# Attention of the second block: key and value columns projected once, the keys copied across partitions by DMA

### What does this kernel compute?

```python
for l in range(DEPTH):                                  # DEPTH = 2
    h = rms_norm_2(x, norm_mix_pre[l])
    a_q, a_kv, a_gate, d_q, d_kv, b_in, c_in = jnp.split(h @ w_in[l], splits, axis=-1)
    qa = a_q.reshape(bsz, seq, NSA_KV, NSA_R, HEAD_DIM)             # 2 groups x 4 heads x 64
    kv = a_kv.reshape(bsz, seq, 3, 2, NSA_KV, HEAD_DIM)
    ...
    o_cmp, p_cmp = nsa_compressed_attention(qa, k_cmp, v_cmp)
    qa_rot = apply_rope(qa, cos, sin)
    o_slc = nsa_selected_attention(qa_rot, apply_rope(kv[:, :, 1, 0], cos, sin), kv[:, :, 1, 1], sel)
    o_win = banded_attention(qa_rot, apply_rope(kv[:, :, 2, 0], cos, sin), kv[:, :, 2, 1], NSA_WINDOW, None)
    o_a = ga[:, :, 0] * o_cmp + ga[:, :, 1] * o_slc + ga[:, :, 2] * o_win
    ...
    qd = apply_rope(d_q.reshape(bsz, seq, SWA_KV, SWA_R, HEAD_DIM), cos, sin)
    kvd = d_kv.reshape(bsz, seq, 2, SWA_KV, HEAD_DIM)
    o_d = banded_attention(qd, apply_rope(kvd[:, :, 0], cos, sin), kvd[:, :, 1], SWA_WINDOW, swa_sinks[l])
```

### What was edited?

Seven tiles are projected per group. KSW holds the selected keys in partitions 0 to 63 and the window keys in 64 to 127; KVD holds the SWA keys in the lower and the SWA values in the upper half. VSW is as before, in the second step now; the third step is KVD alone. After the rotation a DMA copies the keys to the other half of the partitions (two for KSW, into another place of the tile of rotated keys; one for KVD), and TensorE waits for these copies ahead of the third round and of the first SWA round. The rotation of KVD covers 64 partitions.

```diff
-QA0, QA1, KS, KW, VSW, KD, VD, QD0, QD1 = range(9)
-NT = 9
-STEPS = ((QA0, QA1), (KS, KW), (VSW, KD, VD), (QD0, QD1))
-HALVES = {KS: (KV_A + 256,) * 2, KW: (KV_A + 512,) * 2, VSW: (KV_A + 384, KV_A + 640),
-          KD: (KV_D,) * 2, VD: (KV_D + 128,) * 2}
+QA0, QA1, KSW, VSW, KVD, QD0, QD1 = range(7)
+NT = 7
+STEPS = ((QA0, QA1), (KSW, VSW), (KVD,), (QD0, QD1))
+HALVES = {KSW: (KV_A + 256, KV_A + 512), VSW: (KV_A + 384, KV_A + 640), KVD: (KV_D, KV_D + 128)}
...
-    BANK_OF = {QA0: 4, QA1: 5, KS: 0, KW: 1, VSW: 3, KD: 6, VD: 7, QD0: 6, QD1: 7}
-    ROPED = (QA0, QA1, KS, KW, KD, QD0, QD1)
+    BANK_OF = {QA0: 4, QA1: 5, KSW: 0, VSW: 1, KVD: 6, QD0: 6, QD1: 7}
+
+    ROPED = (QA0, QA1, KSW, KVD, QD0, QD1)
+    NROPED, FLIPS = len(ROPED), 3
+    R_KSW, R_KWS, R_KD, R_QD = 2, 3, 4, 5
+    PLACE = (0, 1, R_KSW, R_KD, R_QD, R_QD + 1)
+    ROWS = [64 if t == KVD else P for t in ROPED]
     CMP, SLC, WIN, SWA = range(4)
+
+    def swapped(g, i):
+
+        of = [16 * (ROWS[x] // 32) if x % 3 == i % 3 else 0 for x in range(NROPED)]
+        return g * sum(of) + sum(of[:i + 1])
+
+    def keys_of(br, a):
+
+        at = {SLC: (R_KSW, R_KWS), WIN: (R_KWS, R_KSW), SWA: (R_KD, R_KD)}[br][a]
+        return roped[64 * a:64 * a + 64, at, :]
...
-                    for block_of in range(4):
+                    for block_of in range(ROWS[i] // 32):
                         to, at = 32 * block_of, 32 * (block_of ^ 1)
-                        sp.dma_start(roped[to:to + 32, i, :], raw[at:at + 32, t, :]).then_inc(swap_landed[i % 3], 16)
+                        sp.dma_start(roped[to:to + 32, PLACE[i], :], raw[at:at + 32, t, :]).then_inc(swap_landed[i % 3], 16)
+
+            def flip_keys(g, t):
+
+                sp.wait_ge(rotated, g * NROPED + (ROPED.index(t) + 1))
+                if t == KSW:
+                    for to, at in ((0, 64), (64, 0)):
+                        sp.dma_start(roped[to:to + 64, R_KWS, :], roped[at:at + 64, R_KSW, :]).then_inc(flipped, 16)
+                else:
+                    sp.dma_start(roped[64:P, R_KD, :], roped[0:64, R_KD, :]).then_inc(flipped, 16)
...
                     swap_halves(g, j)
+                    if j == 1:
+                        flip_keys(g, KSW)
+                    if j == 3:
+                        flip_keys(g, KVD)
...
-                    if j == 3:
-                        pe.wait_ge(copied, g * NT + (KD if t == QD0 else VD) + 1)
+                    if t == QD0:
+                        pe.wait_ge(copied, g * NT + KVD + 1)
...
-                        if t < 2:
-                            pe.wait_ge(copied, g * NT + (KW if t == 0 else VSW) + 1)
+                        if t == 0:
+                            pe.wait_ge(copied, g * NT + VSW + 1)
                         if t == 2:
-                            pe.wait_ge(rotated, g * 7 + 4)
+                            pe.wait_ge(rotated, g * NROPED + 3)
+                            pe.wait_ge(flipped, 16 * (g * FLIPS + 2))
                             pe.wait_ge(v_ready, g * 2 + 2)
                         if t == NSA_ROUNDS:
-                            pe.wait_ge(rotated, g * 7 + 7)
+                            pe.wait_ge(rotated, g * NROPED + NROPED)
+                            pe.wait_ge(flipped, 16 * (g * FLIPS + FLIPS))
...
-                                        k = roped[h, {SLC: 2, WIN: 3, SWA: 4}[br], k0 + part * n:k0 + (part + 1) * n]
+                                        k = keys_of(br, a)[:, k0 + part * n:k0 + (part + 1) * n]
...
-                for i in range(4):
+                for i in range(3):
                     rotate(i)
...
                     if t in (1, 4, 5):
-                        rotate({1: 4, 4: 5, 5: 6}[t])
+                        rotate({1: 3, 4: 4, 5: 5}[t])
```

More of the change, by code:

```diff
@@ L2373, in attend @@
         CONSTS = 16 * 8
-        SWAP = 16 * 4
+        flipped = sems[50]
         FIRST = (16 * DMAS[0], 16 * DMAS[1])
@@ L2389, in swap_halves @@
                         continue
-                    n = g * 7 + i
+                    n = g * NROPED + i
                     if i == 0:
@@ L2394, in swap_halves @@
                     if n >= 3:
-                        m = n - 3
-                        done = sum(1 for x in range(m + 1) if x % 7 % 3 == m % 7 % 3)
-                        sp.wait_ge(swap_landed[m % 7 % 3], SWAP * done)
+                        sp.wait_ge(swap_landed[i % 3], swapped((n - 3) // NROPED, (n - 3) % NROPED))
                     sp.wait_ge(copied, g * NT + (t + 1))
-                    for block_of in range(4):
+                    for block_of in range(ROWS[i] // 32):
                         to, at = 32 * block_of, 32 * (block_of ^ 1)
-                        sp.dma_start(roped[to:to + 32, i, :], raw[at:at + 32, t, :]).then_inc(swap_landed[i % 3], 16)
+                        sp.dma_start(roped[to:to + 32, PLACE[i], :], raw[at:at + 32, t, :]).then_inc(swap_landed[i % 3], 16)
[6 more added lines that the diff above has]
+                    sp.dma_start(roped[64:P, R_KD, :], roped[0:64, R_KD, :]).then_inc(flipped, 16)
             sp.dma_start(gate_w[:, :, :], layer_columns(w_in, layer, GATE_A, 24)).then_inc(gate_w_loaded, 16)
@@ L2431, in _ @@
                 for i, t in enumerate(ROPED):
-                    n = g * 7 + i
+                    n, rows = g * NROPED + i, slice(0, ROWS[i])
                     pool.wait_ge(copied, g * NT + (t + 1))
@@ L2435, in _ @@
                         pool.wait_ge(rotated, n - 1)
-                    nc.gpsimd.tensor_tensor(cross[:, n % 2, :], raw[:, t, :], rope[:, 0, :], ALU.mult).then_inc(turned_with_cos, 1)
+                    nc.gpsimd.tensor_tensor(cross[rows, n % 2, :], raw[rows, t, :], rope[rows, 0, :], ALU.mult).then_inc(turned_with_cos, 1)
             ahead.fold(pool, 0)
@@ L2465, in turn_values @@
             def turn_values(g):
-                for i, t in enumerate((VSW, VD)):
+                for i, t in enumerate((VSW, KVD)):
                     pe.wait_ge(copied, g * NT + (t + 1))
@@ L2556, in _ @@
                                     else:
-                                        q = roped[h, (5 if br == SWA else 0) + pr, q_at]
-                                        k = roped[h, {SLC: 2, WIN: 3, SWA: 4}[br], k0 + part * n:k0 + (part + 1) * n]
+                                        q = roped[h, (R_QD if br == SWA else 0) + pr, q_at]
+                                        k = keys_of(br, a)[:, k0 + part * n:k0 + (part + 1) * n]
                                     at = i * w + part * n
@@ L2601, in _ @@
                                 for j in range(nk):
-                                    v_at = 64 if br == WIN else 0
+                                    v_at = 0 if br == SLC else 64
                                     for a in range(2):
@@ L2727, in rotate @@
                 def rotate(i):
[L2728 to L2734, removed]
-                for i in range(4):
+                    n, rows = g * NROPED + i, slice(0, ROWS[i])
+                    to = roped[rows, PLACE[i], :]
+                    dve.wait_ge(swap_landed[i % 3], swapped(g, i))
+                    nc.vector.tensor_tensor(to, to, rope[rows, 1, :], ALU.mult).then_inc(crossed, 1)
+                    dve.wait_ge(crossed, n + 1)
+                    dve.wait_ge(turned_with_cos, n + 1)
+                    nc.vector.tensor_tensor(to, to, cross[rows, n % 2, :], ALU.add).then_inc(rotated, 1)
+                for i in range(3):
                     rotate(i)
```

### What does the profiler show before the change?

One profiled execution on the slowest core, in us unless ns is written; L12 is line 12 of the kernel. 1 busy time (PEld: TensorE's weight loads), 2 busy tenths in 40 slices (PEclk: granted clock), 3 DMA queues, 4 the chain that ended last, 5 costly groups with the idle time before them and its releaser, 6 DMA issues. The chain is left out here.

```text
span 4380.4 us, 51708 instructions
## 1 busy us (share of the span) xinstructions
PE 4137.6 (94%) x18773; PEld 2959.1 (68%) x18773; DVE 2080.1 (47%) x3617; ACT 907.9 (21%) x1785; POOL 1110.7 (25%) x862
## 2 busy tenths in 40 slices
PE   7998989998999899999989998999899899989998
PEld 3446958885666478874578644888645686448886
DVE  2556543322343343322467624775324676247753
ACT  2332211000233211002340101222123401012211
POOL 0003414441100044430026200544300262005443
PEclk9998999998999899999999999999899999999998
DMA  6210123324342033234123222232351132222322
GB/s 219 68 47 34 58 57 87 86 82 147 116 121 77 24 87 86 84 100 97 37 52 88 80 68 67 77 86 82 90 99 37 50 88 80 69 67 77 86 82 72
DMA packets 621530, 351.72 MB, mean 80 GB/s; under 512 B 68194, under 2 KB 591395, under 8 KB 621388
## 3 DMA queue, kind: packets, MB, share of 16 engines
q1 hardware_dynamic: 608236, 329.79, 27.8%
q10 hardware_dynamic: 13152, 20.02, 1.3%
HBM read 340.28 MB, written 2.13 MB: 78 GB/s over the span
## 5 line engine op out<-in xcount | busy, mean ns | idle before, releaser
L754 PE MATMUL psum<-h_normed,weight_slot 128*128 128x256 f32 x2816 | 646.4, 383 | 22.8 <-DVE h_normed L512 14.8
L754 PEld LDWEIGHTS psum<-h_normed,weight_slot 128*128 128x128 f32 x2816 | 540.6, 192 | 104.8 <-issue 28.6
L754 PE MATMUL psum<-sums_in,weight_slot 128*128 128x256 f32 x2112 | 485.1, 379 | 7.1 <-DVE sums_in L788 4.0
L754 PEld LDWEIGHTS psum<-sums_in,weight_slot 128*128 128x128 f32 x2112 | 400.8, 190 | 63.7 <-issue 4.7
L722 POOL TENSOR_TENSOR weight_slot<-weight_slot 128x512 f32<-128x512 f32 (+1 forms) x136 | 178.4, 1312 | 976.9 <-DMA weight_slot<-in_w_ffn_in 433.1
L817 DVE COPY work<-psum 128x256 f32<-128x256 f32 x136 | 57.4, 422 | 680.0 <-PE psum L754 590.6
L3388 DVE SCALAR_TENSOR_TENSOR u<-raw,vectors,u 128x511 f32<-128x511 f32 (+1 forms) x176 | 217.6, 1256 | 94.0 <-ACT u L3367 81.1
L2460 PE MATMUL psum<-h_normed,weight_slot 128*128 128x512 f32 x576 | 254.8, 600 | 1.0 <-ACT raw L2643 1.0
L754 PE MATMUL psum<-sums_hidden,weight_slot 128*128 128x256 f32 x1056 | 243.6, 379 | 0.0
L1092 PE MATMUL psum<-h_normed,weight_slot 128*128 128x512 f32 x512 | 233.0, 611 | 1.6 <-PEq L202 1.6
L2857 PE MATMUL psum<-sums_of_h,weight_slot 128*128 128x256 f32 x1024 | 226.2, 379 | 0.0
(11 more groups left out here) (468 smaller groups left out, 6373.9 us busy)
## 6 DMA issues: line engine op xcount, KB each, us to landing
weight_slot<-in_w_ffn_in SPq DMA_DIRECT2D x88, 512.0 KB, 5.0
weight_slot<-in_ffn_w_up SPq DMA_DIRECT2D x88, 512.0 KB, 4.7
weight_slot<-in_w_gate SPq DMA_DIRECT2D x64, 512.0 KB, 5.0
weight_slot<-in_w_in SPq DMA_DIRECT2D x40, 512.0 KB, 5.1
weight_slot<-in_dsw_w_in SPq DMA_DIRECT2D x36, 512.0 KB, 6.6
weight_slot<-in_gdn_w_in SPq DMA_DIRECT2D x32, 512.0 KB, 15.9
weight_slot<-in_w_ffn_out SPq DMA_DIRECT2D x64, 256.0 KB, 3.5
tile_ahead<-in_w_ada SPq DMA_DIRECT2D x16, 1024.0 KB, 6.9
```

Source lines behind the costliest of these rows:

```text
L754: last = nc.tensor.matmul(c.ps[:, 4 * bank + r // 2, (r % 2) * self.HALF:(r % 2 + 1) * self.HALF], c.slots[s][:, b * 512 + k * P:b * 512 + ...
```

### How long did it take before?

| | before |
|---|---|
| median time | 4384.31 us |
| span of the profiled execution | 4380.4 us |
| TensorE matmul busy | 4137.6 us (94%) |
| TensorE weight load busy | 2959.1 us (68%) |
| VectorE busy | 2080.1 us (47%) |
| ScalarE busy | 907.9 us (21%) |
| GpSimd busy | 1110.7 us (25%) |
| projections of this attention (L2460) | 576 records, 254.8 us busy, 1.0 us idle before |

### What happened to the run time?

Run time went down by 1.3%.

| | before | after |
|---|---|---|
| median time | 4385.77 us (4379.62 to 4388.04) | 4329.38 us (4320.58 to 4332.29) |
| ratio | | 0.9871, 95% interval 0.9859 to 0.9883 |
| span of the profiled execution | 4380.4 us | 4330.5 us |
| TensorE matmul busy | 4137.6 us | 4086.2 us |

The medians differ by 56.4 us; the before of this table has one run more than the three known ahead. The two profiled executions differ by 49.9 us. A timed run of the changed kernel lies 1.8 us above its span (4332.29 us against 4330.5), so the profile of before stands for some 4382.2 us, 3.6 us under its median; that of after is the slowest of its four runs, 2.9 us above its median. These two account for the 6.5 us between 56.4 and 49.9.

What follows compares the result with a forecast made beforehand. TensorE was taken to bound the kernel where the change acts. From 4384.3 us, less 55.4 us of projection work, plus about 2 us of waits for QD loads, it predicted 4331 us, range 4320 to 4343.

Steps and rivals of the forecast that it cites:

- 2 us of new waits: QD loads, wanted after one tile and one scoring round: a loss of 0 to 4 us in all, counted as about 2.
- eight tiles of projection less on TensorE: Two tiles dropped per group, two layers of two groups: 8 x 6.92 = 55.4 us of TensorE work on the path.
- What else got lighter: Fewer rotations on VectorE and GpSimd, copies on ScalarE and half-swaps by DMA; taken as already hidden, so no gain.
- The new chain: Rotated keys copied by DMA to the other partitions before the third scoring round; in the second group landing by 2165.
- the slack that was forecast: Second group, first layer: copies land by 2165, third round starts at 2176.5, some 11 us of slack.

### Why was the prediction right?

The forecast was 4331 us, within 4320 to 4343; the measured median was 4329.38 us, ratio 0.9871 (0.9859 to 0.9883), so a gain of 56.4 us by the medians and of 51 to 62 us by the interval, where 53.4 us were forecast (55.4 us of work less 2 us of new waits).

**The main cause: eight tiles of projection less on TensorE, which bounds this stage.** The forecast took 6.92 us a tile, from five tiles that stood back to back in 34.60 us, and 8 x 6.92 = 55.4 us in all. After the change the three tiles left take 20.87 us, so the two dropped ones were worth 34.60 - 20.87 = 13.73 us, 6.87 us each; the medians differ by 56.4 us. That it is this work was shown from both ends: with the changed kernel's two merged tiles projected twice, the time was 4385.52 us, that of the kernel before (ratio 1.0001, 0.9991 to 1.0011); with nothing done to the kernel before but 7/8 of the products of two tiles per group left out, it was 4336.88 us against 4383.59 us, 46.7 us less where 48.4 us of products went and 1.3 us of new waits for weights came in.

**What else got lighter was worth nothing that the runs resolve.** One rotation fewer per group, half a rotation less for KVD, fewer DMA issues and copies were taken as hidden. They were: the kernel with the tiles projected twice has all of these savings and gains nothing (between 3.9 us less and 4.8 us more than before).

**The new chain is hidden, with the slack that was forecast.** The keys are projected in the second step, half-swapped, rotated and copied to the other partitions, and the third scoring round is the first to read the copies. The forecast put their landing 12.5 us after the end of the key step and some 11 us ahead of the third round. The trace of the changed kernel (second group, first layer) has the key step's end at 2143.57 (SyncE's next load is issued there), the copies landed near 2156.4, 12.8 us later, and the third round at 2167.35, 11 us after that. One link was longer than forecast: the rotation's second operation took 1.66 us and not 0.69, beside a GpSimd multiplication; the estimate of the landing had room for it. Leaving the copies out gave 4331.97 us, no gain; issuing them only when the round was due gave 4343.09 us, with a wait of 3.0 us at that round in each of the four groups, so the early issue is what makes them free.

**Small terms that were off.** For the weights of the QD tiles, wanted sooner, the forecast set aside 0 to 4 us and counted 2. No projection waited for a load: in the second group QD0 started 7.77 us after the loads were issued, without a wait, and in the changed kernel TensorE's projection group has 0.0 us of idle time before it, where the kernel before has 1.0 us. These are the groups of the page, before and then after (line, operation, tile, count, then busy time and mean ns of one, then idle time before and its releaser):

```profile
L2460 PE MATMUL psum<-h_normed,weight_slot 128*128 128x512 f32 x576 | 254.8, 600 | 1.0 <-ACT raw L2643 1.0
```

```profile
L2485 PE MATMUL psum<-h_normed,weight_slot 128*128 128x512 f32 x448 | 200.7, 604 | 0.0
```

The 1.0 us was left out of the forecast: four waits of about 0.25 us in which QD0 waited for ScalarE to copy the second of three tiles out of its bank. Now KVD is alone in its step and is copied while the first scoring round runs. So 2 us counted did not come, and 1 us not counted went. That is as much as the 3.0 us between the forecast gain of 53.4 us and the 56.4 us of the medians, but the interval spans 51 to 62 us, so the timed runs do not confirm terms this small.

**What stays open.** In the profiles the second groups give 14.03 us each, at full clock on both sides: 13.73 us of products and some 0.26 us of the wait that went. The other stretches differ by more or less than two tiles (11.40 and 14.52 us less with the first group, 0.55 and 2.44 us more in the scoring rounds after the second group's projections), and their granted clock differs between the two profiles (in the first layer's first group 0.95 before and 0.93 after). Single executions of one kernel lie up to 13.5 us apart (4378.41 to 4391.88 us with the merged tiles projected twice), and no run was made to tell clock from waits there.

### What carries over to other kernels?

Where the timeline shows an engine's work back to back with no idle time before it, a duplicate of that work is a gain of its full length, as long as nothing else is then wanted too early. Here the arithmetic of one stretch (34.60 us for five tiles) forecast the gain of all four, and what got lighter on the other engines added nothing. A product that was computed twice only to have it in both halves of the partitions can be replaced by a DMA copy, if that copy is issued well ahead of its reader: here 14 us ahead it cost nothing that the runs resolve, and at the last moment it cost 3.0 us each time. Check the slack by following the chain (copy out of PSUM, half-swap, rotation, copy, landing) with durations from the rows, and count that the consumer also moves earlier by what is saved.

### What did the runs show of the hardware?

**VectorE held up by GpSimd.** In the second group's scoring rounds VectorE's four scalings of 256 columns, which take 1.38 us together elsewhere, took 5.29 us in the changed kernel (4.32 us in the same place before). The timeline of VectorE and then that of GpSimd, changed kernel:

```profile
2180.66 5.29 DVE L2819 TENSOR_SCALAR probs<-probs,stats,nsa_gates 128x256 f32<-128x256 f32 x4
...
2188.72 1.38 DVE L2819 TENSOR_SCALAR probs<-probs,stats,nsa_gates 128x256 f32<-128x256 f32 x4
```

```profile
2180.52 1.26 POOL L2861 TENSOR_TENSOR weight_slot<-weight_slot 128x512 f32<-128x512 f32 x1 [9.89 <-DMA weight_slot<-in_w_in]
2181.86 1.26 POOL L2863 TENSOR_TENSOR weight_slot<-weight_slot 128x512 f32<-128x512 f32 x1
2183.20 1.26 POOL L2865 TENSOR_TENSOR weight_slot<-weight_slot 128x512 f32<-128x512 f32 x1
2184.54 1.26 POOL L2867 TENSOR_TENSOR weight_slot<-weight_slot 128x512 f32<-128x512 f32 x1
```

The slow stretch lasts from 2180.66 to 2185.95, and GpSimd's four additions, which fold weights for the next stage, from 2180.52 to 2185.80; four scalings, one per addition. In the kernel before, the last of GpSimd's four additions ends at 2207.48; the fourth scaling starts at 2207.6, behind it, and is the one that takes 0.40 us. These are its two rows, VectorE's and GpSimd's, and then the durations of the four scalings (lowest, median and highest, in ns):

```profile
2203.64 4.32 DVE L2792 TENSOR_SCALAR probs<-probs,stats,nsa_gates 128x256 f32<-128x256 f32 x4
2206.22 1.26 POOL L2840 TENSOR_TENSOR weight_slot<-weight_slot 128x512 f32<-128x512 f32 x1
L2792 DVE TENSOR_SCALAR probs<-probs,stats,nsa_gates x4: 400/1366/1418, 2203.6 to 2207.6; 128x256 f32<-128x256 f32 x4
```

The Trainium skill, "SBUF — State Buffer", section "Who interferes with whom", says that the two engines share a pair of ports, that a VectorE operation which uses both pairs contends for it, as a tensor_scalar can, and that the one that comes second blocks for the whole instruction; the trace agrees, VectorE starting 0.14 us behind GpSimd. The rotation's addition that took 1.66 us and not 0.69 in the changed kernel also runs beside a GpSimd operation that began just before it:

```profile
2151.11 1.26 POOL L2461 TENSOR_TENSOR cross<-raw,rope 64x512 f32<-64x512 f32 x1 [5.60 <-ACT raw L2670]
2151.27 1.66 DVE L2761 TENSOR_TENSOR turned_q<-turned_q,cross 128x512 f32<-128x512 f32 x1
```

TensorE waits 5.47 us for the slowed scalings and goes on at 2186.00, so GpSimd's additions, though nothing in this stage needs them, hold up the path by up to 5.29 - 1.38 = 3.9 us. The kernel before shows a wait of only 2.18 us at the like place, but its TensorE ran at a granted clock of 0.50 there (2200.38 to 2208.01) and so was busy for longer. Counted from the third round, the scalings start after 13.31 us in both kernels, and TensorE goes on after 17.68 us before and 18.65 us after; the 0.97 us between them is the difference of the scalings, 5.29 - 4.32. The collision is in both kernels, and its removal was not tried.

**The clock falls in the scoring rounds.** The windows of the changed kernel (columns as above) show the lower of the two levels, 0.50 of 2.4 GHz, that is 1.2 GHz, for 13.0 us in the first group of the first layer, and full clock behind it:

```profile
2058.64:2071.67 13.03, 13.03 (x64) 8.81 (x64) 11.71 (x26) 6.41 (x23) 0.00 (x0) 0.50 0.23 51
2071.67:2112.00 40.33, 34.26 (x375) 26.66 (x376) 34.69 (x80) 30.03 (x83) 0.00 (x0) 1.00 0.01 1
```

TensorE had been idle for 1.10 and 1.48 us just before, at the first hand-overs between the engines. Before the change the like stretch lasted 9.3 us (2071.34 to 2080.60), and in its second layer the same rounds ran at 1.00 (3268.46 to 3300.00) though TensorE had been idle for 1.10 and 1.47 us there too, so these waits alone are not shown to be what brings the clock down. Whether and how long it falls differs between the two profiles and between the layers; how much it adds to the difference between their spans was not measured.
